# The last level of a triangular inversion computes its transposed result directly

### What is the reference?

```python
L = jnp.where(tri_strict, einsum('bhnid,bhnjd->bhnij', k_beta, kc) * decay, 0.0)
A = L + jnp.eye(C)
sol = triangular_solve(A, rhs, left_side=True, lower=True, unit_diagonal=True)
u, w = sol[..., :Dv], sol[..., Dv:]
def step(S, xs):
    v_new = u_i - einsum('bhcd,bhde->bhce', w_i, S)
    o = einsum('bhcd,bhde->bhce', qd, S) + einsum('bhij,bhje->bhie', qk_i, v_new)
    S = S * exp(gl) + einsum('bhcd,bhce->bhde', kd, v_new)
```

### What does the change do?

At the last level the second product is taken with the operands exchanged: `pc` is stationary and the right half of `invt` moves, so that the result is the transposed correction, 64x64 for each head. ScalarE copies the whole of `invt` to `lows` as soon as the level's first product has read `lows`. VectorE then subtracts the product from the upper right corner and writes it to `lows`. The last level has no transposes. Waits that counted the last level's copies count its subtractions instead.

```diff
-                def invt(g, c, level):
-
-                    return lows(g, c) if level == LEVELS[-1] else heads(x[:, 4 + 2 * g + c % 2, :])
+                def invt(g, c):
+
+                    return heads(x[:, 4 + 2 * g + c % 2, :])
+
+                def corner(a):
+
+                    return a[0:64, :, 64:128]
...
                                     if at >= 2:
-                                        pe.wait_ge(d_ttc, at - 2 + e + 1)
+                                        pe.wait_ge(d_ttc if lv else d_t, at - 2 + e + 1)
...
                                     for n in range(4):
-                                        ins = nc.tensor.matmul(ps[5 + e][:, 64 * n:64 * n + 64], invt(g, c, 0)[:, n, :],
-                                                               pc(c)[:, n, :], start=True, stop=True)
+                                        if s == LEVELS[-1]:
+                                            ins = nc.tensor.matmul(ps[5 + e][0:64, 64 * n:64 * n + 64], pc(c)[:, n, :],
+                                                                   invt(g, c)[:, n, 64:128], start=True, stop=True)
+                                        else:
+                                            ins = nc.tensor.matmul(ps[5 + e][:, 64 * n:64 * n + 64], invt(g, c)[:, n, :],
+                                                                   pc(c)[:, n, :], start=True, stop=True)
                                     ins.then_inc(d_tp, 1)
                                 for e in range(2):
                                     c = 2 * pr + e
-                                    pe.wait_ge(d_t, at + e + 1)
-                                    for n in range(4):
-                                        ins = nc.tensor.transpose(ps[5 + e][:, n * P:(n + 1) * P], inv(g, c)[:, n, :], ident)
-                                    ins.then_inc(d_tt, 1)
+                                    if s != LEVELS[-1]:
+                                        pe.wait_ge(d_t, at + e + 1)
+                                        for n in range(4):
+                                            ins = nc.tensor.transpose(ps[5 + e][:, n * P:(n + 1) * P], inv(g, c)[:, n, :], ident)
+                                        ins.then_inc(d_tt, 1)
                                     fill(1)
...
-                                    act.wait_ge(d_tt, at + e + 1)
-                                    nc.scalar.activation(invt(g, c, s), heads(ps[5 + e][:, :]), ACT.Copy).then_inc(d_ttc, 1)
+                                    if s == LEVELS[-1]:
+                                        act.wait_ge(d_ttc, at - 2 + e + 1)
+                                        act.wait_ge(d_p, at + e + 1)
+                                        nc.scalar.activation(lows(g, c), invt(g, c), ACT.Copy).then_inc(d_ttc, 1)
+                                    else:
+                                        act.wait_ge(d_tt, 4 * q + 2 * lv + e + 1)
+                                        nc.scalar.activation(invt(g, c), heads(ps[5 + e][:, :]), ACT.Copy).then_inc(d_ttc, 1)
                                     fill(1)
...
                                     dve.wait_ge(d_tp, at + e + 1)
-                                    ev = x[:, 2 * g + e, :].rearrange("p (b e s) -> p b e s", e=2, s=s)[:, :, 0, :]
-                                    nc.vector.tensor_tensor(ev, ev, ps[5 + e][:, 0:256].rearrange("p (b s) -> p b s", s=s),
-                                                            ALU.subtract).then_inc(d_t, 1)
+                                    if s == LEVELS[-1]:
+                                        dve.wait_ge(d_ttc, at + e + 1)
+                                        nc.vector.tensor_tensor(corner(lows(g, c)), corner(invt(g, c)),
+                                                                ps[5 + e][0:64, 0:256].rearrange("p (h c) -> p h c", h=4),
+                                                                ALU.subtract).then_inc(d_t, 1)
+                                    else:
+                                        ev = x[:, 2 * g + e, :].rearrange("p (b e s) -> p b e s", e=2, s=s)[:, :, 0, :]
+                                        nc.vector.tensor_tensor(ev, ev, ps[5 + e][:, 0:256].rearrange("p (b s) -> p b s", s=s),
+                                                                ALU.subtract).then_inc(d_t, 1)
```

More of the change, by code:

```diff
@@ L1458, in _ @@
                                 else:
-                                    pe.wait_ge(d_ttc, 24)
+                                    pe.wait_ge(d_t, 24)
                                 for n in range(4):
@@ L1542, in fetch_inverse @@
                             else:
-                                act.wait_ge(d_ttc, 6 * g + 6)
+                                act.wait_ge(d_t, 6 * g + 6)
                             for at, away in ((0, inv_away), (4, invt_away)):
```

### What did one profiled run look like?

One profiled execution on the slowest core, in us unless ns is written; L12 is line 12 of the kernel. 1 busy time (PEld: TensorE's weight loads), 2 busy tenths in 40 slices (PEclk: granted clock), 3 DMA queues, 4 the chain that ended last, 5 costly groups with the idle time before them and its releaser, 6 DMA issues. The chain is left out here.

```text
span 2814.8 us, 33154 instructions
## 1 busy us (share of the span) xinstructions
PE 2600.1 (92%) x13041; PEld 2094.9 (74%) x13041; DVE 1427.4 (51%) x2585; ACT 1076.0 (38%) x1872; POOL 909.5 (32%) x402
## 2 busy tenths in 40 slices
PE   4988999898989999988998989999899998999998
PEld 3766768797867888856776778877788886786787
DVE  5279738653625541035994676444443304746323
ACT  3345454235332322233554522453333223336522
POOL 1432231112434444334222221134344443332343
PEclk8999999999999999989999989999999999999999
DMA  6211315634233423222131366333223333651232
GB/s 232 75 60 61 121 60 148 178 120 150 90 105 124 145 91 99 91 87 63 61 119 62 98 151 182 108 122 100 75 90 103 96 95 122 132 131 46 75 112 83
DMA packets 339838, 299.96 MB, mean 107 GB/s; under 512 B 56974, under 2 KB 319460, under 8 KB 338660
## 3 DMA queue, kind: packets, MB, share of 16 engines
q1 hardware_dynamic: 287716, 279.49, 32.0%
q10 hardware_dynamic: 51968, 18.35, 2.6%
HBM read 267.89 MB, written 29.93 MB: 106 GB/s over the span
## 5 line engine op out<-in xcount | busy, mean ns | idle before, releaser
L273 PE MATMUL ps<-hh,split 128*128 128x512 f32 x3808 | 1292.9, 407 | 52.1 <-POOL split L220 31.8
L220 POOL TENSOR_TENSOR split<-ring,split 128x1024 fp32r<-128x1024 f32 (+2 forms) x342 | 805.4, 2356 | 1458.2 <-ACT split L216 1458.1
L273 PEld LDWEIGHTS ps<-hh,split 128*128 128x128 f32 x3808 | 730.0, 192 | 223.9 <-POOL split L220 56.1
L273 PE MATMUL ps<-hl,split 128*128 128x512 f32 x1904 | 754.2, 396 | 0.0
L216 ACT ACTIVATE split<-ring 128x1024 fp32r<-128x1024 f32 (+2 forms) x342 | 347.6, 1018 | 897.1 <-PE ps L273 672.4
L273 PEld LDWEIGHTS ps<-hl,split 128*128 128x128 f32 x1904 | 366.3, 192 | 72.0 <-issue 7.4
L273 PE MATMUL ps<-split 128*128 128x512 f32 x1152 | 291.5, 409 | 10.4 <-PEq L978 8.5
L273 PEld LDWEIGHTS ps<-split 128*128 128x128 f32 x1152 | 218.8, 190 | 76.1 <-issue 19.2
L2122 PE MATMUL ps<-split 128*128 128x512 f32 x1056 | 247.5, 395 | 0.0
L2122 PEld LDWEIGHTS ps<-split 128*128 128x128 f32 x1056 | 198.2, 188 | 46.3 <-issue 5.7
L560 POOL TENSOR_TENSOR split<-ring,split 128x1024 fp32r<-128x1024 f32 x32 | 75.9, 2372 | 357.2 <-ACT split L552 357.2
(11 more groups left out here) (396 smaller groups left out, 3221.0 us busy)
## 6 DMA issues: line engine op xcount, KB each, us to landing
ring<-in_w_in_dram SPq DMA_DIRECT2D x60, 1024.0 KB, 5.3
ring<-in_w_up_dram SPq DMA_DIRECT2D x44, 1024.0 KB, 5.1
ring<-in_w_ada_dram SPq DMA_DIRECT2D x64, 512.0 KB, 3.8
ring<-in_w_in_dram SPq DMA_DIRECT2D x34, 512.0 KB, 5.2
big<-in_w_ada_dram SPq DMA_DIRECT2D x16, 1024.0 KB, 8.3
ring<-in_w_down_dram SPq DMA_DIRECT2D x16, 896.0 KB, 4.9
ring<-in_w_swa_out_dram SPq DMA_DIRECT2D x8, 1024.0 KB, 5.2
ring<-in_w_dn_out_dram SPq DMA_DIRECT2D x8, 1024.0 KB, 5.2
```

Source lines behind the costliest of these rows:

```text
L220: on.tensor_tensor(halves(pt, nk)[1], slot(n, nk)[:, :, e * P:(e + 1) * P], halves(pt, nk)[0], ALU.subtract).then_inc(low_made, 1)
L273: ins = nc.tensor.matmul(ps[bank[gt]][0:m, :], w[:, k, :], r[:, k, :], start=(k == 0 and w is w_high and r is rhs[0]), stop=(k == nk - 1 a ...
```

### How fast was the old version?

| | |
|---|---|
| median of 3 runs | 2817.19 us (2815.6 to 2820.2) |
| the profiled execution | 2816.6 us, span 2814.8 us |
| TensorE matmul busy | 2600.1 us, 92% |
| VectorE busy | 1427.4 us, 51% |
| ScalarE busy | 1076.0 us, 38% |
| GpSimd busy | 909.5 us, 32% |
| mean granted TensorE clock | 0.967 |

### What happened to the run time?

The kernel needs nearly the same time, 0.38% less.

| | before | after |
|---|---|---|
| median | 2819.23 us (2815.54 to 2823.70, 9 runs) | 2809.35 us (2799.88 to 2815.82, 9 runs) |
| ratio | | 0.9962, 95% interval 0.9949 to 0.9976 |
| the profiled execution | 2816.6 us, span 2814.8 us | 2809.53 us, span 2807.7 us |
| TensorE matmul busy | 2600.1 us | 2594.9 us |
| mean granted TensorE clock | 0.967 | 0.964 |

The change makes the kernel 9.9 us (0.38%) faster; by the interval, 6.8 to 14.4 us.

What follows compares the result with a forecast made beforehand. TensorE was taken to bound the inversion: 4.0 us saved a layer, 8 us in both, less a microsecond for later waits, leaves 7 us. The forecast was 2810.2 us, with a range of 2806.5 to 2815.5.

Steps and rivals of the forecast that it cites:

- TensorE sets the pace in the stage: First layer's inversion: TensorE busy 91.19 of 93.00 us, so its own time and short waits were said to count.
- A last level of 3.25 us, so 8 us saved by the transposes and their wait: Last-level pass: 1.75 us product plus two 0.75 us fillers, saving 0.85 or 1.45 us; 4.0 us a layer.
- The product itself keeps its 64 moving columns, so I expect it to stay as long: Last level's second product on TensorE: claimed unchanged in length, about 1.75 us where it did not begin out of a wait.
- ScalarE's copy leaves the path: Last level: ScalarE's copy, which waited 23.4 us on the transposes, was claimed able to run beside the product.
- the way to the other side: VectorE, held at its subtraction by ScalarE's copy, delays the next mask about 1 us in 16 blocks: 2826 us; slower 0.06.
- A microsecond lost to later waits: After the last levels: a microsecond taken off the 8 us saving for VectorE work that slips into later waits.
- All passed on to the end: From the inversion to the kernel's end: all 7 us claimed to arrive, TensorE being nearly saturated afterwards too.

### Why was the prediction right, and where its sum was off?

The prediction was 2810.2 us with a range of 2806.5 to 2815.5, the measured median 2809.35 us. The direction and the place were right. The sum held one wrong term, a product that was expected to keep its length and saved 4.3 us. The total hides that in part, as the kernel before takes 2819.23 us by the median of nine runs, 2.0 more than the 2817.19 of three runs that the prediction started from.

The stage here is the inversion of a layer from the second product of the second level on, up to the recurrence's first product. It has four passes. A last level is counted from the start of its second product to the next work after its two fillers.

**The main cause.** The last level of the inversion costs TensorE less, and TensorE is the engine that sets the pace there. The four last levels of a layer took 16.78 us before and 10.64 after, so 12.3 us less in both layers, in three parts. The 64 transposes are the largest: put back alone, without a wait, they lengthened the last levels by 3.27 us a layer, 6.5 us in all. The second part is the narrower stationary operand of the second product: widened again from 64 to 128 columns, with nothing else changed but the 64 further output rows that come with it, it lengthened them by 2.15 us a layer, 4.3 us in all. The third is TensorE's wait for VectorE's subtraction ahead of the transposes, 0.7 us in the third pass of each layer. With all three put back, and ScalarE's copy still beside the product, the stage was as long as before within 0.04 us.

**TensorE sets the pace in the stage: right.** It was busy for 0.98 of the stage before and after, and its busy time fell by 5.44 us in a stretch that became 5.34 us shorter.

**A last level of 3.25 us, so 8 us saved by the transposes and their wait: right in kind.** The transposes and waits were 6.5 and 1.4 us, together 7.9.

**"The product itself keeps its 64 moving columns, so I expect it to stay as long": this step failed.** The product went from 1.73 to 1.07 us in a pass. With the stationary operand widened again to 128 columns it took 1.70 us, so its spacing had been set by the stationary side. The trace of the kernel before points to the loading: the 16 weight loads of the second product form one row without idle time, 1.99 us beside the product's 1.89 (kernel before, timeline of all engines, the weight loader's row beside the third pass's product, which begins at 570.29):

```profile
570.06 1.99 PEld L1432 LDWEIGHTS ps<-wk,x 128*128 128x128 f32 x16
```

That the load is the limit, and not the number of output rows, is argued and not shown, since the run widened both together.

Exchanging the operands put the 64-column tile on the stationary side. A load's record fell from 192 to 138 ns and the time per record from 1.73 / 16 = 108 ns to 1.07 / 16 = 67 ns, although as many columns move as before. The 67 ns hold the way in and out of the narrow group. Inside a group the loads start closer together, as two rows of the changed kernel show, one of narrow loads and one of wide loads of a second level (timeline of the weight loader):

```profile
574.35 1.01 PEld L1437 LDWEIGHTS ps<-x,wk 128*64 128x64 f32 x16 [0.36 <-DVE wk L1731]
...
1699.37 0.97 PEld L1440 LDWEIGHTS ps<-wk,x 128*128 128x128 f32 x8 [1.27 <-DVE wk L1731]
```

Less the last record these are (1.01 - 0.138) / 15 = 58 ns from load to load, and (0.97 - 0.192) / 7 = 111 ns.

The missing term is 8 x 0.66 = 5.3 us by the product alone, and 4.3 us as the last levels show it: 0.59 to 0.60 us in six of the eight, and 0.38 in the first pass of each layer, where the narrow loads of the second chunk also have to wait 0.25 us for its mask. The Trainium skill, on its page TensorE: Matmul & The Clock Gate, section LDWEIGHTS, gives a load as its columns divided by 1.2 in nanoseconds and says that "it's the 128 columns that matter", not the rows. By that rule 128 columns take 107 ns and 64 take 53, an estimate. The trace agrees within 5 ns for both, with 111 and 58 ns from load to load.

**ScalarE's copy leaves the path: right, but worth nothing.** The subtraction waited only for the product, 2.2 us in all, and never for the copy. So the way to the other side that the prediction named, VectorE held by ScalarE's copy until the time is 2826 us, didn't occur.

**A microsecond lost to later waits: right in kind, and 1.0 to 1.7 us in size.** The last levels gave 12.3 us, the stages 10.5 (11.3 in a second profiled execution of the changed kernel). Entering the narrow product costs 0.09 us in each of the three passes of a layer that don't wait for the mask (the level's first product for the second chunk starts 1.68 us ahead of it instead of 1.59), 0.5 us in both layers; with the stationary operand 128 columns wide again that was gone.

The rest is one wait of TensorE for VectorE in each layer, and behind both stands VectorE's own wait for modulation weights that DMA brings (L464 and L467): 3.0 us in four waits in the changed kernel, 1.4 us in two in the kernel before. With the transposes put back it was 1.7 us in two, and neither level below was longer than before. That TensorE got to these points sooner while the weights came no sooner is the likely reason, but argued only. In the first layer the wait falls into the second level of the third pass. The subtraction (L1746) starts only behind the late instruction, and the transposes (L1448) wait for it (changed kernel, timeline of all engines):

```profile
568.51 1.00 DVE L467 SCALAR_TENSOR_TENSOR vs<-ring,c_act,vs 128x256 f32<-128x256 f32 x2 [0.52 <-DMA ring<-in_w_ada_dram]
...
569.43 0.41 DVE L1746 TENSOR_TENSOR x<-x,ps 128x256 f32<-128x256 f32 x1
...
569.90 0.65 PE L1448 MATMUL ps<-cst,x 128*128 128x128 f32 x4 [0.34 <-DVE x L1746]
```

Counted from its second product to the next level, that level is 0.55 us longer than before in this execution and 0.34 in the other. In the second layer, in the second level of the second pass, the late VectorE instruction (L464) ran beside one of GpSimd and became slow. The mask (L1731) came behind it, and TensorE stood for the mask inside the second product (L1440; changed kernel, timeline of all engines):

```profile
1696.44 2.54 DVE L464 TENSOR_SCALAR vs<-ring,c_act 128x256 f32<-128x256 f32 x1 [0.91 <-DMA ring<-in_w_ada_dram]
...
1696.47 2.37 POOL L560 TENSOR_TENSOR split<-ring,split 128x1024 fp32r<-128x1024 f32 x1 [13.60 <-ACT split L552]
...
1698.91 0.41 DVE L1731 TENSOR_TENSOR wk<-ps,cst 128x256 f32<-128x256 f32 x1
...
1699.37 1.10 PE L1440 MATMUL ps<-wk,x 128*128 128x64 f32 x8 [1.13 <-DVE wk L1731]
```

The same point in the kernel before had the mask (L1717) first and the slow instruction behind it:

```profile
1699.19 2.37 POOL L560 TENSOR_TENSOR split<-ring,split 128x1024 fp32r<-128x1024 f32 x1 [14.80 <-ACT split L552]
...
1699.41 0.43 DVE L1717 TENSOR_TENSOR wk<-ps,cst 128x256 f32<-128x256 f32 x1 [0.90 <-PE ps L1418]
...
1699.75 2.09 DVE L467 SCALAR_TENSOR_TENSOR vs<-ring,c_act,vs 128x256 f32<-128x256 f32 x1
```

That level is 0.65 us longer than before in this execution and 0.12 in the other.

**All passed on to the end: neither confirmed nor refuted within some microseconds.** The stages gave 10.5 and 11.3 us in two executions of the changed kernel; its median is 9.9 us below the kernel before in a first set of runs (6.8 to 14.4) and 8.8 in a second, where the ratio is 0.9969, 0.9957 to 0.9981. Outside the inversion one execution differs from another by up to 9 us (2615.7 to 2625.0 us for the same work), and this time goes with TensorE's mean granted clock (0.970 to 0.964). At equal clock, an estimate over 57 runs of the two kernels and the three variants, the changed kernel is 9.2 us faster (standard error 1.1). So that 2810.2 and 2809.35 us agree within 1 us is luck: the starting value was 2.0 us too low and the gain, 7 us forecast and 9.9 measured, 2.9 us too small.

With the wide load, the transposes and their wait all put back, the kernel was still 0.1% faster than before (interval 0.02% to 0.19%) while the stage was as long as before. Its runs had a mean granted clock of 0.967 against 0.965; at equal clock the estimate leaves 0.4 us (standard error 1.0), no difference. Why its clock was higher stays open.

### What carries over to other kernels?

Of a small matrix product, count the columns on the stationary side as well as those that move: where the weight loader's row runs as long as the product's, exchanging the operands so that the narrower tile is stationary can shorten it (here from 1.73 to 1.07 us), and may give the transposed result for nothing. A transpose in the stream of the engine that sets the pace costs its spacing plus its wait, whoever reads it; computing the transposed tile directly removes both. For gains of a few microseconds in 2800, read the stage between two landmarks in the trace, where repetition agreed to 0.6 us; the times of one program spread over up to 16 us. Where runs differ in their mean granted clock, look at them at equal clock too.

### What did the runs show of the hardware?

**The narrow load is not pulled ahead here.** Before the 128-column products the weight loader starts while the last filler still runs (at 570.06 in the row above, with the product at 570.29). It did so too, 0.23 us ahead, when the changed kernel's product was given a 128-column stationary operand (550.53 against 550.76). The 64-column loads start together with their product (changed kernel, timeline of all engines, second pass):

```profile
551.82 0.42 DVE L1731 TENSOR_TENSOR wk<-ps,cst 128x256 f32<-128x256 f32 x1 [0.70 <-PE ps L1422]
...
552.13 0.40 PE L273 MATMUL ps<-hh,split 128*128 128x512 f32 x1
...
552.46 1.01 PEld L1437 LDWEIGHTS ps<-x,wk 128*64 128x64 f32 x16 [0.36 <-DVE wk L1731]
552.46 1.15 PE L1437 MATMUL ps<-x,wk 128*64 128x64 f32 x16
```

The row names VectorE's mask, but that ended at 552.24; the product enters 0.33 us after the start of the last filler's record, where the spacing is 0.23 to 0.24 before a wide one. In spite of that the narrow form is shorter by 0.5 us in each pass that finds its mask ready.

**VectorE ran slow beside GpSimd.** The VectorE instructions of 128x256 above took 2.54 and 2.09 us beside GpSimd's 2.37 us subtraction; in quiet stretches the same lines (L464 and L467) took 0.34 to 0.35 and 0.47 to 0.49 us. Which VectorE instruction meets the GpSimd one depends on the order of a few hundred nanoseconds, and that is one way in which shorter work on TensorE brought a small wait elsewhere here.

**The clock after a wait.** TensorE stands 8 to 9 us (8.12 and 9.03 in the first layer) for the inverse's blocks ahead of the stage and comes back at the lower level of its clock: the granted clock is 0.50 from 502.00 to 506.00 us in the kernel before, and 0.50 from 505.04 to 511.19 in the changed one. When it rises again differs from trace to trace, though the code up to there is the same in all the kernels. From the inversion's first product to the second product of the second level the first layer took 13.5 us in the kernel before, 13.8 with the transposes put back, 16.4 or 16.5 in two executions of the changed kernel, 16.6 with the stationary operand widened and 17.1 with all put back. The first level of the first pass (from its second product to that of the next level) in the second and the first layer of the kernel before, and then in the first and the second layer of the changed one, with the granted clock as the third number from the end:

```profile
1665.88:1676.20 10.32, 10.32 (x58) 9.53 (x56) 4.04 (x11) 1.19 (x2) 0.00 (x0) 0.72 0.44 127
507.91:515.53 7.62, 7.62 (x58) 7.03 (x56) 3.95 (x11) 1.19 (x2) 0.00 (x0) 1.00 0.73 206
```

```profile
511.19:521.49 10.30, 10.30 (x58) 9.51 (x57) 4.05 (x11) 1.20 (x2) 0.00 (x0) 0.73 0.48 140
1667.02:1674.69 7.67, 7.67 (x57) 7.08 (x56) 3.95 (x11) 1.20 (x2) 0.00 (x0) 0.99 0.66 189
```

The same work takes 7.6 us at full clock (2.4 GHz) and 10.3 us where a part of it ran at the lower level (1.2 GHz). In the kernel before it was the second layer that lost 2.7 us, in the changed one the first: a comparison of one layer alone over the whole stage would have shown 2.4 or 7.9 us for the same change.
